# The compressed branch of a block-sparse attention: four token tiles in one softmax, and filler pieces between the steps

### What is the reference?

```
n_cmp = (s - CMP_BLOCK) // CMP_STRIDE + 1          # 31
k_cmp = rope(compress(k_cmp_raw, pe_kc, w1_kc, w2_kc, n_cmp), positions[:, cmp_end_np])
v_cmp = compress(v_cmp_raw, pe_vc, w1_vc, w2_vc, n_cmp)
s_c = jnp.einsum("bqgrd,bkgd->bgrqk", qb, k_cmp) * scale
p_c = masked_softmax(s_c, cmp_end[None, :] <= t[:, None])
o_c = jnp.einsum("bgrqk,bkgd->bqgrd", p_c, v_cmp)
o = gb[..., 0:1] * o_c + gb[..., 1:2] * o_s + gb[..., 2:3] * o_w
```

### Which lines change?

All scores of the four tiles are computed first, into columns of the same two PSUM banks; VectorE and ScalarE do one softmax over 32 rows of 31 entries for each token (992 elements to a partition, before 248 in each of four rounds). Then come transposition and product tile by tile, with two PSUM banks and four buffers of transposed probabilities in turn. The 32 filler pieces are spread 4, 4, 2, 10, 3, 3, 3, 3 over the whole chain: after the transposed value hidden layer, after the product of the values, after the transposition of the keys, after the scores, and after each transposition of probabilities. A one-element exponential stands ahead of the pieces on ScalarE. The zeroing of the buffer of probabilities, twice as large, moves later on GpSimd.

```
@@ -348,9 +348,9 @@
         hidk = at("hidk", o, [P, 2, GROUPS * NCMP])
         hidv = at("hidv", o + 512, [P, 2, GROUPS, 4, 32])
         vbd = at("vbd", o + 2560, [P, GROUPS, 4, HD])
-        scb = at("scb", o + 4608, [P, 8, NCMP])
-        pc = at("pc", o + 5632, [P, 2, 8, 32])
-        pcT = at("pcT", o + 7680, [P, 2, P])
+        scb = at("scb", 16448, [P, ST, 8, NCMP])
+        pc = at("pc", 24640, [P, ST, 8, 32])
+        pcT = at("pcT", 28736, [P, ST, 2, P])
         kcn, kcr = at("kcn", o + 8704, [32, P]), at("kcr", o + 9216, [32, P])
         kcT = at("kcT", o + 9728, [P, 32])
         cosT, sinT = at("cosT", o + 9856, [P, 5, HD]), at("sinT", o + 11136, [P, 5, HD])
...
@@ -521,9 +521,12 @@
         KX_N = [4] * 13 + [3] * 4
         assert sum(KX_N) == len(late) and KX_STEP + len(KX_N) == 2 * ST * PER_GROUP + 2
 
-        def cmp_pieces(c):
-
-            return early[8 * c:8 * c + 8]
+        CMP_N = (4, 4, 2, 10, 3, 3, 3, 3)
+        assert sum(CMP_N) == len(early)
+
+        def cmp_pieces(i, j=None):
+
+            return early[sum(CMP_N[:i]):sum(CMP_N[:i + 1 if j is None else j])]
 
         def item_pieces(s):
 
...
@@ -778,12 +781,12 @@
             low_parts(1)
             for j in range(32):
                 own.link(pool.memset(invf[:, j:j + 1], float(np.float32(THETA ** (-j / 32.0)))))
-            own.link(pool.memset(zT[:, :, 0:2], 0.0))
-            own.tell(pool.memset(pc[:, :, :, :], 0.0), const_ready)
+            own.tell(pool.memset(zT[:, :, 0:2], 0.0), const_ready)
             low_parts(G["gates"].chunks[-1].n)
 
             pool.wait_ge(qkT_ready, 8)
             own.link(pool.memset(vbd[:, :, :, :], 0.0))
+            own.link(pool.memset(pc[:, :, :, :], 0.0))
             own.tell(pool.memset(hidv[:, :, :, :, :], 0.0), hid_zero)
             low_parts(G["cg"].chunks[0].n)
             for s in range(STEPS):
...
@@ -1036,12 +1039,12 @@
                     own.tell(act.copy(xTh[:, ct, :], qbuf[:, ct % 2, :]), conv_hi)
 
 
-            for c in range(ST):
-                act.wait_ge(c_shift, c + 1)
-                if c >= 2:
-                    act.wait_ge(c_tr, c - 1)
-                own.tell(act.activation(pc[:, c % 2, :, 0:NCMP], scb[:, :, :], ACT.Exp, scale=HD ** -0.5), c_exp)
-                pieces_out(cmp_pieces(c))
+            own.link(act.activation(rms[:, 63:64], eps_col[:, 0:1], ACT.Exp))
+            pieces_out(cmp_pieces(0, 3))
+            act.wait_ge(c_shift, 1)
+            own.tell(act.activation(pc[:, :, :, 0:NCMP].rearrange("p c h j -> p (c h) j"),
+                                    scb[:, :, :, :].rearrange("p c h j -> p (c h) j"), ACT.Exp, scale=HD ** -0.5), c_exp)
+            pieces_out(cmp_pieces(3, 8))
 
 
             def att_square(i):
...
@@ -1686,31 +1689,32 @@
                                                       in1=bank[0][:, :], op0=ALU.mult, op1=ALU.mult), conv_q)
 
 
-            for c in range(ST):
-                dve.wait_ge(c_scores, 2 * c + 2)
+            dve.wait_ge(c_scores, 2)
+            for g in range(GROUPS):
+                own.link(dve.tensor_tensor(scb[:, :, 4 * g:4 * g + 4, :], SB[g][:, 0:4 * ST * NCMP]
+                                           .rearrange("p (c h j) -> p c h j", c=ST, h=4),
+                                           bc(cmask[:, :, None, :], [P, ST, 4, NCMP]), ALU.add))
+            rows = scb[:, :, :, :].rearrange("p c h j -> p (c h) j")
+            stats = small[:, 0:8 * ST]
+            own.link(dve.tensor_reduce(stats, rows, X, ALU.max))
+            own.tell(dve.tensor_tensor(rows, rows, bc(stats[:, :, None], [P, 8 * ST, NCMP]), ALU.subtract), c_shift)
+            dve.wait_ge(c_exp, 1)
+            own.link(dve.tensor_reduce(stats, pc[:, :, :, 0:NCMP].rearrange("p c h j -> p (c h) j"), X, ALU.add))
+            own.link(dve.reciprocal(stats, stats))
+            by_tile = stats.rearrange("p (c h) -> p c h", c=ST)
+            own.link(dve.tensor_tensor(by_tile, by_tile, gates[:, :, 0:24:3], ALU.mult))
+            own.link(dve.tensor_scalar(stats[:, 0:8], stats[:, 0:8], small[:, 95:96], None, ALU.mult))
+            for c in range(ST + 1):
+                if c < ST:
+                    dve.wait_ge(c_tr, c + 1)
+                    own.tell(dve.tensor_copy(pcT[:, c, :, :], TB[c % 2][:, 0:2 * P].rearrange("p (g q) -> p g q", g=2)),
+                             c_trin)
                 if c:
-                    dve.wait_ge(c_exp, c)
-                for g in range(GROUPS):
-                    own.link(dve.tensor_tensor(scb[:, 4 * g:4 * g + 4, :],
-                                               SB[g][:, 0:4 * NCMP].rearrange("p (h j) -> p h j", h=4),
-                                               bc(cmask[:, c, None, :], [P, 4, NCMP]), ALU.add))
-                own.link(dve.tensor_reduce(small[:, 16:24], scb[:, :, :], X, ALU.max))
-                own.tell(dve.tensor_tensor(scb[:, :, :], scb[:, :, :], bc(small[:, 16:24, None], [P, 8, NCMP]),
-                                           ALU.subtract), c_shift)
-                dve.wait_ge(c_exp, c + 1)
-                own.link(dve.tensor_reduce(small[:, 24:32], pc[:, c % 2, :, 0:NCMP], X, ALU.add))
-                own.link(dve.reciprocal(small[:, 24:32], small[:, 24:32]))
-                own.link(dve.tensor_tensor(small[:, 32:40], small[:, 24:32], gates[:, c, 0:24:3], ALU.mult))
-                if c == 0:
-                    own.link(dve.tensor_scalar(small[:, 32:40], small[:, 32:40], small[:, 95:96], None, ALU.mult))
-                dve.wait_ge(c_tr, c + 1)
-                if c:
+                    i = c - 1
                     dve.wait_ge(c_out, c)
-                own.tell(dve.tensor_copy(pcT[:, :, :], TB[0][:, 0:2 * P].rearrange("p (g q) -> p g q", g=2)), c_trin)
-                dve.wait_ge(c_out, c + 1)
-                own.tell(dve.tensor_tensor(yatt[:, c, :].rearrange("p (h d) -> p h d", h=8),
-                                           bank[3][:, :].rearrange("p (h d) -> p h d", h=8),
-                                           bc(small[:, 32:40, None], [P, 8, HD]), ALU.mult), c_used)
+                    own.tell(dve.tensor_tensor(yatt[:, i, :].rearrange("p (h d) -> p h d", h=8),
+                                               bank[2 + i % 2][:, :].rearrange("p (h d) -> p h d", h=8),
+                                               bc(stats[:, 8 * i:8 * i + 8, None], [P, 8, HD]), ALU.mult), c_used)
 
 
             def branch_out(ph):
...
@@ -2411,42 +2415,48 @@
                     pe.matmul(TB[0][0:NCMP, g * HD:(g + 1) * HD], hidk[:, m, g * NCMP:(g + 1) * NCMP], w2k[:, m, :],
                               start=m == 0, stop=m == 1)
             turn_hidden(1)
+            x_pieces(cmp_pieces(0))
             pe.wait_ge(cmp_kv_in, 2)
             for g in range(GROUPS):
                 for m in range(2):
                     mm = pe.matmul(TB[1][:, g * HD:(g + 1) * HD], hidv[:, m, g, :, :].rearrange("p r j -> p (r j)"),
                                    w2v[:, m, :], start=m == 0, stop=m == 1)
             mm.then_inc(cmp_kv, 1)
+            x_pieces(cmp_pieces(1))
             pe.wait_ge(kc_rot, 1)
             pe.transpose(TB[0][:, 0:NCMP], kcr[0:NCMP, :], ident[0:NCMP, 0:NCMP]).then_inc(kc_tr, 1)
+            x_pieces(cmp_pieces(2))
             pe.wait_ge(kcT_ready, 1)
             pe.wait_ge(cmp_kv_in, 6)
             for c in range(ST):
-                if c:
-                    pe.wait_ge(c_shift, c)
                 for t in range(PER_GROUP):
                     for g in range(GROUPS):
                         ps = slice(HD * g, HD * g + HD)
-                        o = t * NCMP
+                        o = (PER_GROUP * c + t) * NCMP
                         mm = pe.matmul(SB[g][:, o:o + NCMP], qT[ps, t, c * P:(c + 1) * P], kcT[ps, 0:NCMP],
                                        start=True, stop=True)
-                        if t == PER_GROUP - 1:
+                        if c == ST - 1 and t == PER_GROUP - 1:
                             mm.then_inc(c_scores, 1)
-                x_pieces(cmp_pieces(c))
-                pe.wait_ge(c_exp, c + 1)
+            x_pieces(cmp_pieces(3))
+            pe.wait_ge(c_exp, 1)
+            for c in range(ST + 1):
+                if c < ST:
+                    if c >= 2:
+                        pe.wait_ge(c_trin, c - 1)
+                    for g in range(GROUPS):
+                        mm = pe.transpose(TB[c % 2][:, g * P:(g + 1) * P],
+                                          pc[:, c, 4 * g:4 * g + 4, :].rearrange("p h j -> p (h j)"), ident[:, :])
+                    mm.then_inc(c_tr, 1)
+                    x_pieces(cmp_pieces(4 + c))
                 if c:
+                    i = c - 1
                     pe.wait_ge(c_trin, c)
-                for g in range(GROUPS):
-                    mm = pe.transpose(TB[0][:, g * P:(g + 1) * P],
-                                      pc[:, c % 2, 4 * g:4 * g + 4, :].rearrange("p h j -> p (h j)"), ident[:, :])
```

(14 more changed lines are left out.)

### What does the profiler show before the change?

One profiled execution on the slowest core, in us unless ns is written; L12 is line 12 of the kernel. 1 busy time (PEld: TensorE's weight loads), 2 busy tenths in 40 slices (PEclk: granted clock), 3 DMA queues, 4 the chain that ended last, 5 costly groups with the idle time before them and its releaser, 6 DMA issues. The chain is left out here.

```text
span 1780.4 us, 22500 instructions
## 1 busy us (share of the span) xinstructions
PE 1681.0 (94%) x8603; PEld 1336.8 (75%) x8603; DVE 643.7 (36%) x1189; ACT 663.6 (37%) x1001; POOL 732.6 (41%) x639
## 2 busy tenths in 40 slices
PE   7989889988989999999989989998999999999999
PEld 5767668767668888878868767666678788888887
DVE  6431665262323111111147364443458341213131
ACT  4223377363344233222245434332554432323230
POOL 5223324363143444454435533332345444545453
PEclk9999899998999999999999999998999999999999
DMA  4243102232131332343222223221145323232321
GB/s 171 74 142 103 60 25 73 71 118 72 48 95 49 122 112 79 96 148 88 85 82 77 95 79 133 83 89 56 48 167 183 95 73 117 82 108 88 102 94 49
DMA packets 155307, 166.06 MB, mean 93 GB/s; under 512 B 14413, under 2 KB 116928, under 8 KB 155200
## 3 DMA queue, kind: packets, MB, share of 16 engines
q1 hardware_dynamic: 144736, 149.11, 26.2%
q10 hardware_dynamic: 10464, 15.51, 2.5%
HBM read 155.69 MB, written 9.30 MB: 93 GB/s over the span
## 5 line engine op out<-in xcount | busy, mean ns | idle before, releaser
L773 POOL TENSOR_TENSOR w_low<-raw,w_high 128x512 fp32r<-128x512 f32 x505 | 670.3, 1359 | 931.7 <-ACT w_high L916 931.3
L916 ACT CAST w_high<-raw 128x2048 fp32r<-128x2048 f32 (+1 forms) x128 | 241.1, 1884 | 251.5 <-PE bank L2306 240.4
L2311 PE MATMUL bank<-xT_high,w_high 128*128 128x512 f32 (+1 forms) x672 | 249.4, 376 | 0.0
L2312 PE MATMUL bank<-xT_low,w_high 128*128 128x512 f32 (+1 forms) x672 | 248.9, 375 | 0.0
L2302 PE MATMUL bank<-w_high,hid_high 128*128 128x512 f32 x432 | 171.9, 398 | 0.3 <-ACT w_high L916 0.3
L2303 PE MATMUL bank<-w_high,hid_low 128*128 128x512 f32 x432 | 169.8, 393 | 0.0
L2223 PE MATMUL bank<-xT_high,w_high 128*128 128x512 f32 (+1 forms) x360 | 154.3, 429 | 5.6 <-DVE xT_low L1527 3.2
L2315 PE MATMUL bank<-xT_high,w_low 128*128 128x512 f32 (+1 forms) x672 | 156.4, 375 | 0.6 <-POOL w_low L773 0.6
L2312 PEld LDWEIGHTS bank<-xT_low,w_high 128*128 128x128 f32 x672 | 127.5, 190 | 22.4
L2225 PE MATMUL bank<-xT_high,w_low 128*128 128x512 f32 (+1 forms) x360 | 144.3, 401 | 0.0
L2311 PEld LDWEIGHTS bank<-xT_high,w_high 128*128 128x128 f32 x672 | 127.4, 190 | 22.4
(11 more groups left out here) (425 smaller groups left out, 2567.2 us busy)
## 6 DMA issues: line engine op xcount, KB each, us to landing
raw<-in_w_in SPq DMA_DIRECT2D x33, 1024.0 KB, 5.0
raw<-in_w_down SPq DMA_DIRECT2D x26, 1024.0 KB, 5.0
raw<-in_w_gate_up SPq DMA_DIRECT2D x44, 512.0 KB, 5.0
raw<-in_w_up SPq DMA_DIRECT2D x16, 1024.0 KB, 5.3
raw<-in_w_kv_x SPq DMA_DIRECT2D x8, 1024.0 KB, 5.4
raw<-in_w_out SPq DMA_DIRECT2D x8, 1024.0 KB, 5.0
gate_dram<-qbuf ACTq DMA_DIRECT2D x20, 256.0 KB, 2.0
sg<-gate_dram ACTq DMA_DIRECT2D x6, 768.0 KB, 5.3
```

The costliest lines, as they stand in the source:

```text
L773: ins = pool.tensor_tensor(low[:, cs], full[:, cs], high[:, cs], ALU.subtract)
L916: own.tell(act.copy(split_slot(c, wh), split_slot(c, raw)), wh_done)
L2311: pe.matmul(ps[:, t0:t1], ch[:, k, cs], xh[:, k, t0:t1], start=q == 0, stop=False)
L2312: pe.matmul(ps[:, t0:t1], ch[:, k, cs], xl[:, k, t0:t1], start=False, stop=False)
```

### How long did it take before?

| what | us |
|---|---|
| median of three runs (lowest, highest) | 1784.61 (1782.98, 1785.0) |
| time of the profiled execution | 1782.14 |
| its span in the profile | 1780.4 |
| TensorE busy over the span | 1681.0 (94%) |
| VectorE, ScalarE, GpSimd busy | 643.7, 663.6, 732.6 |
| mean granted clock of TensorE | 0.979 |
| from the end of the transposed value hidden layer (L2398) to the first attention scores (L2461) | 102.2 to 145.9 |
| one filler piece at full clock, start to start | 0.68 |
| TensorE's wait for the copy of the transposed keys (L1656) | 0.3 |
| the copy of the transposed probabilities (L1709) | 0.42 |

### Faster or slower?

About level: a run takes 0.37% less time than it did.

The changed kernel takes 1777.26 us (median of 9 runs, 1773.28 to 1781.39), the kernel before beside it 1784.03 us (9 runs, 1782.23 to 1785.46). The ratio is 0.9963, 95% interval [0.9953, 0.9973]: 6.8 us less. Repeated later against 9 more runs of before it was 1775.58 against 1782.36 us, ratio 0.9964 [0.9950, 0.9978], again 6.8 us.

The account below looks back on a forecast made before the run. TensorE was taken to bound the kernel; 6.8 us of idle time plus 2.6 us of clock made 9.4 us, less 1 us for seams and clock dips: 8.4 us gained, so 1776.2 us, expected within 1773.8 to 1780.5 us.

Parts of the forecast that it names:

- what the change can win: From 98 to 146 us: TensorE's idle time and its slow clock in that stretch; its work stays the same.
- 6.8 us of idle time: TensorE's waits in the compressed branch, ahead of the scores and in the tile loop: 6.8 us claimed to go.
- 4.1 us ahead of the scores: TensorE's waits for hidden values (1.1 us), rotated keys (2.7) and the transposed keys' copy (0.3), claimed filled by ten pieces.
- 2.7 us in the loop over tiles: TensorE's waits for four copies of transposed probabilities, claimed hidden by three filler pieces after each transposition: 2.7 us.
- starts earlier than before: Split of the second weight chunk: claimed to start earlier, with the chunk needed only after sixteen pieces; no time charged.
- up to 2.6 us to the clock: TensorE at clock 0.50 from 107.1 to 112.7 us: most of 2.6 us goes if the clock no longer falls.
- 1 us off for seams: Deduction of 1 us from the 9.4 us sum, for seams and a clock that may still dip.
- wide softmax at about 5 us: Chain behind the scores: about 5 us, covered by ten filler pieces (6.8 us) with under 2 us to spare.
- The estimate of 1.2 us: One reduction in the wide softmax at 992 elements: 1.2 us, from 0.41 us at 248 and 0.69 at 512.
- Its way to the other side: Wide chain or second chunk's split late, TensorE idles 8 to 10 us, clock falls: about 1787 us; slower has chance 0.04.

### Why the prediction held in the total and missed in its terms

The kernel became 6.8 us faster, from 1784.03 to 1777.26 us, because TensorE, which bounds it, stands idle less in the compressed branch: its waits there went from 7.7 to 2.8 us, 4.9 us less. With the filler pieces moved ahead of the scores and the old softmax kept, the kernel gained 5.2 us (95% interval 3.0 to 7.5); with the wide softmax and no pieces ahead of the scores it gained 2.0 us (0.4 to 3.4). The prediction was 1776.2 us, 1.1 us too low, and a gain of 8.4 us, 1.6 us too high. That it came so near is in part luck, as its terms missed in both directions: the waits gave 1.9 us less than it had, the clock nothing that the timed runs show where it had up to 2.6 us, and the matmuls that follow each other more closely gave about 1.5 us where it took 1 us off.

- It said that what the change can win is TensorE's idle time and its slow clock in the branch. This held in the main: TensorE's matmuls stayed 8603, and behind the branch the first traces take the same, 1634.9 against 1634.6 us.
- It said that 6.8 us of idle time goes, 4.1 us ahead of the scores and 2.7 us in the loop over tiles. This is the term that failed: 4.9 us went. The 2.7 us of the loop went in full, but a wait of 1.9 us for the rotated keys stayed. The step behind it was that the second weight chunk's split "starts earlier than before", which was counted as harmless. On GpSimd it now ran beside VectorE's rotation of the keys, and three operations of 0.28 us took 0.40, 1.25 and 1.24 us. With the split held back until the keys were ready they took 0.28 us again, the wait was gone, and the kernel took 1773.8 and 1771.48 us in two sets of runs, 3.5 and 4.1 us less than the changed kernel.
- It gave up to 2.6 us to the clock, which it read at 0.50 for 5.6 us; the whole stretch before was 6.8 us long. In the first trace of the changed kernel the clock stays at 1.00, but a second trace of it shows 3.4 us at half. Over the timed runs there is no gain of clock to be seen: the mean granted clock, averaged over 50 runs of the kernel before, is 0.9782, and over 14 of the changed one 0.9783, where a vanished stretch of 6.8 us at 0.50 would add 0.5 × 6.8 / 1780 = 0.0019. So this term is shown in a trace and not in the median. It is no mistake of principle: the kernel with the pieces alone did run at a higher mean clock, 0.9800 over twelve runs, and the one with the wide softmax alone at a lower one, 0.9762 over eleven.
- It took 1 us off for seams and for a clock that may still dip. In the first trace the seams went the other way: the stage became 9.1 us shorter, 4.9 us from waits, about 2.8 us from the clock (5.6 us of busy time at half of it), and the other 1.4 us are left for matmuls that follow each other more closely, as the 64 scores, now in one run, do. The second traces of both kernels give almost the same: 9.8 us shorter, 4.9 us from waits, about 3.3 us from the clock, 1.6 us left. This last share is a difference, not measured by itself.
- It sized the wide softmax at about 5 us with under 2 us to spare behind ten filler pieces. Measured: 5.1 us and 1.8 us. The estimate of 1.2 us for a reduction of 992 elements, drawn from 248 and 512, was met at 1.19 us. It did not count the load of ScalarE's table (1.28 us), which stood in this chain before and which the early one-element exponential takes out of it.
- Its way to the other side, a wide softmax or a split that comes too late, did not come about. What cost time was the opposite: the split came early.

The traced stage gained 9.1 us and the medians 6.8 us. Both traced executions of the changed kernel were the fastest of their sets (1773.28 of nine, 1773.03 of five) with a clock of 0.981, where most of the others had 0.978. If the clock's share is left out, as the equal mean clocks suggest, the traces leave 4.9 us of waits and 1.4 to 1.6 us of closer matmuls, 6.3 to 6.5 us, near the median's 6.8. That is argued from the averages and not shown by a run.

What stays open: where the slow stretches of the untraced executions lie isn't known. That some lie behind the 1.9 us wait is likely, as one trace of the changed kernel and the one with the pieces alone have half clock within 7 us behind it, but only argued. And the gap by which holding back the split gained more than its wait, 1.6 and 2.2 us by the medians, isn't accounted for; in either set alone the scatter is large enough to make it.

### What carries over to other kernels?

When filler work is moved ahead, everything that prepares it moves ahead too: before you count a wait as filled, look at which engine's preparation now runs beside the short chain that you wait for. A few short VectorE operations with two SBUF operands are a bad neighbour for a long GpSimd pass; one wait on GpSimd that put it behind them was worth 3.5 and 4.1 us by the medians, about half of the 6.8 us that the whole change had gained. And where the clock of TensorE is part of the gain, read the clock of many runs: one trace can be the luckiest or the unluckiest of its set (here the fastest of nine, the fastest of five and the slowest of twelve).

### What did the runs show of the hardware?

- Beside a GpSimd pass of 128x512 float32 operations (1.27 us each), a VectorE operation of 31x128 with two SBUF operands took 1.24 instead of 0.28 us, over four times as long. GpSimd paid little: its pass of four took 5.09 us beside VectorE and 4.96 us without.
- After the same idle time, TensorE's clock stayed at 0.50 for 6.8 us with 16 score matmuls of 31 columns and then 512-wide ones behind it (two traces), and for 13.6 us with 64 of these score matmuls first (one trace).
- A wait of 1.9 us was followed by half clock 0.6 us later in one kernel (for 6.8 us), and in another with the same work up to there by none in one execution and by 3.4 us, some 6 us later, in the next.
